# One decoder layer on one core: the sweep's next head asked for in four quarters, and its distance table scaled in four slices

## The chip, the cores and the metric

The kernel runs on one core of one Trainium2 chip. The metric is the device time of one execution in microseconds; for a kernel it is the median over several executions. A core has five engines with instruction streams of their own: TensorE (matrix multiplication, PE in the profile, its weight loads PEld), VectorE (DVE), ScalarE (ACT), GpSimd (POOL) and SyncE (SP, which here only asks for transfers). They meet by semaphores: an instruction waits until a counter has reached a number, and adds to one when it is done. A transfer (DMA) is asked for by an engine's queue, carried out by 16 DMA engines that all queues share, and adds to a semaphore when it has landed.

## The reference

One layer works on 2048 rows of width 1024: a mixer of two groups of heads, a cross-attention to 256 memory rows, and a mixture of experts. The change lies in the second group of the mixer, the differential attention: 4 heads, each with two maps of queries and keys of depth 64 and values of width 128.

```python
def diff_attention(q, k, v, lam):
    slopes = alibi_slopes(h_)
    def block(args):
        t = t0 + jnp.arange(Q_BLOCK)
        dist = (t[:, None] - pos[None, :]).astype(jnp.float32)
        s = jnp.einsum('bhmqd,bhmkd->bhmqk', qb, k).astype(jnp.float32) * scale
        s = s - slopes[None, :, None, None, None] * dist
        s = jnp.where(dist >= 0, s, -jnp.inf)
        p = jax.nn.softmax(s, axis=-1)
        attn = p[:, :, 0] - lam * p[:, :, 1]
        return jnp.einsum('bhqk,bhkd->bhqd', attn.astype(v.dtype), v)
```

The slopes are 1/4, 1/16, 1/64 and 1/256 for the four heads. In the mixer the result goes through an RMS normalisation of each row of a head and a gain.

## The kernel before

The program is a row of phases, each a block in which all engines work: a front and a middle for the first group of heads, then `diff_phase` (called the sweep here), the output projection, the cross-attention, the routing and the experts. Each phase begins when the one before has ended on every engine.

**The sweep's work.** It goes through 64 tiles `n`, 16 for each of 4 heads; a tile is 128 queries against all keys up to them, in 1 to 4 chunks of 512 keys. For each chunk TensorE computes the scores of both maps (`score`, L1379), each as three products, because queries and keys are held as a high and a low part (`qk_hi`, `qk_lo`). VectorE adds the distance table to them and takes the maximum (`bias`, L1304; its inputs are the scores in PSUM and the table in SBUF), ScalarE takes the exponential (L1196). Two tiles later VectorE joins the two maps (`join`, L1318, `scalar_tensor_tensor` with both inputs in SBUF), TensorE transposes the result (`turn`, L1400), ScalarE copies it out (L1204), and TensorE multiplies it with the values (`weigh`, L1412). ScalarE then scales the tile's result and sums its squares (L1211, L1213), POOL finishes it (`finish`, L1171 to L1176: the normalisation in `fin`, which has 2 buffers), and SP stores it to `mixed` (`store`, L1129). Before POOL writes a `fin` buffer it waits until the store of two tiles before has landed.

**The distance table.** `tab` has two buffers of 128x2048. Heads 0 and 1 are made at the start. The next heads' tables are the same numbers with a smaller slope, so when all scores of head `h` have been biased, POOL multiplies its buffer by 1/16 in place for head `h + 2`. That stands in POOL's stream behind the last tile's `finish` of head `h` and ahead of the first tile's of head `h + 1`. VectorE waits for it (`tab_ok`) only at the first tile of head `h + 2`, 16 tiles later.

**The heads' rows.** `qk_hi`, `qk_lo` and `v` have two buffers each. Heads 0 and 1 are loaded at the start. `head(h)` asks for a head in six transfers: for the first 512 rows the high part, the low part and the values (`head_qk(h, 0)`, `head_v(h, 0)`: 512, 512 and 256 KB), then the same for the other 1536 rows (1536, 1536 and 768 KB). SP does this for head 2 behind the store of tile 16 and for head 3 behind that of tile 32, each time after the previous user of the buffers is done (`pv_mm`). They are needed at tile 32 and 48.

**Work taken along.** Between the chunks TensorE folds the weights of the later cross-attention. The parts have kinds: `M` and `K` (memory rows and their keys and values, tiles 7 to 29), `Q` (transposed query weights) and `F` and `V` (folded weights, tiles 31 to 62). Their input chunks `wch` are asked for by ScalarE's queue. An `F` or `V` part is split by ScalarE into a high part (`f_hi`, L1245) and by VectorE into the rest (`f_lo`, L1331), with 2 buffers each, and SP stores both (`store_part`, L1124); ScalarE waits until the store of two parts before has landed. In SP's stream the folded parts of tile `n` stand ahead of the store of tile `n - 4`. None belongs to tiles 16 to 30 or 37 to 39; those of tiles 40 and 41 are the first behind head 3's rows.

Of the kernel before, what the change touches and what calls it, by code (L numbers as in the profile page):

```python
# [26 lines left out]
ALU = mybir.AluOpType  # L27
# [6 lines left out]
SEQ = 2048  # L34
NT = SEQ // P
HEADS = 4
# [916 lines left out]
def diff_phase(nc, c, hi_d, lo_d, vd_d, mixed, mem, w_cq, w_ckv, w_co, wqk_d, wvo_d):  # L953
# [9 lines left out]
    def chunks(i):  # L963
        return (i * P + P + W - 1) // W
# [4 lines left out]
    def first(n):  # L969

        return sum(chunks(j % NT) for j in range(n))
# [28 lines left out]
    def parts_of(n):  # L1000
        return [part for p in range(first(n), first(n + 1)) for part in parts_at(p)]

    def stored_part(part):

        return folded.index(part)
# [41 lines left out]
    with ExitStack() as ctx:  # L1047
# [5 lines left out]
        tab = [sb(f"tab{u}", [P, SEQ]) for u in range(2)]  # L1053
# [23 lines left out]
        tab_ok = sem("tab_ok")  # L1077
# [3 lines left out]
        turned, a_out, pv_mm = sem("turned"), sem("a_out"), sem("pv_mm")  # L1081
# [7 lines left out]
        with nc.Block() as block:  # L1089
            @block.sync  # L1090
            def _(sp):
                BOTH = (slice(0, W), slice(W, SEQ))

                def head_qk(h, part):
                    u, cols = h % 2, BOTH[part]
                    sp.dma_start(qk_hi[u][:, :, cols].bitcast(F32), hi_d[h, :, :, cols]).then_inc(head_in[u][part], 16)
                    sp.dma_start(qk_lo[u][:, :, cols].bitcast(F32), lo_d[h, :, :, cols]).then_inc(head_in[u][part], 16)

                def head_v(h, part):
                    u, cols = h % 2, BOTH[part]  # L1100
                    sp.dma_start(v[u][:, cols.start // P:cols.stop // P, :],
                                 vd_d[cols, h * DV:(h + 1) * DV].rearrange("(t p) d -> p t d", p=P)).then_inc(v_in[u][part], 16)

                def head(h):
                    if h >= 2:
                        sp.wait_ge(pv_mm, first((h - 1) * NT))
                    for part in range(2):
                        head_qk(h, part)
                        head_v(h, part)

                def key_value_chunk(m):
                    sp.dma_start(wch[m % 2][:], kin[:, :, m * P:(m + 1) * P]).then_inc(w_ok[m % 2], 16)

                def store_part(part):
                    x = stored_part(part)
                    kind, h, a, mt = part
                    sp.wait_ge(fold_lo, x + 1)
                    for half, src in ((0, f_hi), (1, f_lo)):
                        src = src[:, x % 2, :].bitcast(F32)
                        if kind == "F":  # L1120
                            dst, src = wqk_d[:, half, 2 * a:2 * a + 2, h * MEM:(h + 1) * MEM], src.rearrange("p (r n) -> p r n", r=2)
                        else:
                            dst = wvo_d[:, half, 2 * h + mt, a * 512:(a + 1) * 512]
                        sp.dma_start(dst, src).then_inc(fo_st[x % 2], 16)  # L1124

                def store(n):
                    h, i = n // NT, n % NT
                    sp.wait_ge(finished, n + 1)
                    sp.dma_start(mixed[i * P:(i + 1) * P, GLA_V + h * DV:GLA_V + (h + 1) * DV],  # L1129
                                 fin[n % 2][:]).then_inc(stored[n % 2], 16)  # L1130

                head_qk(0, 0)
                head_v(0, 0)
                for t in range(MT):
                    sp.dma_start(mem_or_wo[:, t, :], mem[t * P:(t + 1) * P, :]).then_inc(mem_in, 16)
                head_qk(0, 1)
                head_v(0, 1)
                key_value_chunk(0)
                key_value_chunk(1)
                head(1)  # L1140
                for n in range(N + 4):
                    if n < N:
                        for part in parts_of(n):
                            if part in folded:
                                store_part(part)
                    if n >= 4:
                        store(n - 4)
                        if n % NT == 4 and NT < n < (HEADS - 1) * NT:
                            head(n // NT + 1)
                for u in range(2):  # L1150
                    sp.wait_ge(stored[u], 16 * N // 2)
                    sp.wait_ge(fo_st[u], 32 * 16)

            @block.gpsimd
            def _(pool):
                o = Order(pool, pool_step)
                for x in range(SLICES):
                    at = SEQ - (x + 1) * SLICE
                    here = slice(at, at + SLICE)
                    o(pool.iota(tab[1][:, here], [[1, SLICE]], base=at - BACK, channel_multiplier=-1, allow_small_or_imprecise_dtypes=True))  # L1160
                    if x == 0:
                        o(pool.affine_select(out=tab[1][:, here], in_=tab[1][:, here], compare_op=ALU.is_ge, fill=NEG, base=BACK - at,
                                             pattern=[[-1, SLICE]], channel_multiplier=1))
                    pool.tensor_scalar(tab[0][:, here], tab[1][:, here], 0.25 * DQK ** 0.5, None, ALU.mult).then_inc(tab_ok, 1)
                pool.wait_ge(tab_ok, SLICES)
                pool.tensor_scalar(tab[1][:], tab[1][:], 0.0625 * DQK ** 0.5, None, ALU.mult).then_inc(tab_ok, 1)

                def finish(n):
                    u, w = n % 2, n % 3
                    pool.wait_ge(sq_ok, n + 1)  # L1170
                    o(pool.tensor_tensor(ms[w][:], ss[w][:], c.eps[:, 0:1], ALU.add))  # L1171
                    o(pool.tensor_tensor(rs[w][:], ms[w][:], c.half[:, 0:1], ALU.pow))
                    if n >= 2:
                        pool.wait_ge(stored[u], 16 * (n // 2))
                    o(pool.tensor_scalar(fin[u][:], o_sb[w][:], rs[w][:, 0:1], None, ALU.mult))
                    pool.tensor_tensor(fin[u][:], fin[u][:], c.gd[:], ALU.mult).then_inc(finished, 1)  # L1176

                pool.tensor_scalar(gcol[:], c.g_cross[:], DH ** -0.5, None, ALU.mult).then_inc(gcol_ok, 1)
                pool.wait_ge(mem_sum, MT)
                o(pool.tensor_tensor(mms[:], mss[:], c.eps[:, 0:MT], ALU.add))  # L1180
                pool.tensor_tensor(mrs[:], mms[:], c.half[:, 0:MT], ALU.pow).then_inc(mem_rs, 1)
                for h in range(HEADS):
                    for i in range(NT):
                        finish(h * NT + i)
                    if h + 2 < HEADS:
                        pool.wait_ge(biased, 2 * first((h + 1) * NT))
                        pool.tensor_scalar(tab[h % 2][:], tab[h % 2][:], 0.0625, None, ALU.mult).then_inc(tab_ok, 1)

            @block.scalar
            def _(act):  # L1190
# [1363 lines left out]
```

## Time and profile before

| what | us |
|---|---|
| median of 3 executions | 2743.56 |
| lowest and highest of them | 2742.68, 2750.02 |
| the profiled execution | 2745.04 |
| its span, first to last instruction | 2743.0 |

The profile is of one execution. Its span is 2.0 us shorter than that execution's time; all positions below are microseconds from the span's start. The sweep runs from about 715 to about 1226 us. TensorE's clock is granted by the chip, at 2.4 GHz or half of it, and the granted clock of a stretch is its mean as a share of full speed. The ends of matmuls are modelled, and spans on POOL are rough.

### The profile page before, as it was taken

Reading aid. Unit: us, or ns where it says so; the run is one execution under the profiler, and the core shown is the slowest. Engines: PE = TensorE matmul, PEld = TensorE weight load, DVE = VectorE, ACT = ScalarE, POOL = GpSimd, SP = SyncE. Lnnn points to the kernel's source line nnn. Section 1 sums busy time; section 2 is a strip of 40 time slices with the busy share of each in tenths; the row PEclk is TensorE's granted clock in tenths of the full one; section 3 lists DMA queues with packets and bytes.
Section 4 is the critical chain, followed back from the end, with each engine's and each line's share of the span. In section 5 each row is a group of like instructions: output and inputs, shape, how many; then the busy total and the mean of one; then the engine's idle time right before and its main releaser. Section 6 shows DMA issues by size and latency. Waiting matters only on the chain. (4 is left out here: it accounts for less than half of the span.)

```text
span 2743.0 us, 40047 instructions
## 1 busy us (share of the span) xinstructions
PE 2477.3 (90%) x14176; PEld 2081.8 (76%) x14176; DVE 1210.2 (44%) x2171; ACT 969.0 (35%) x1801; POOL 383.6 (14%) x604
## 2 busy tenths in 40 slices
PE   7999879999699989989986999996599999999991
PEld 6888778888588867667875888885488888888871
DVE  4222243333466667753212333333544554545445
ACT  4332221111465667652001222221243443434434
POOL 1000001111322232220000000000011111111123
PEclk9999999999899999999997999997699999999995
DMA  5433245454624241426534221223357576476516
GB/s 198 161 135 120 74 170 175 142 166 141 218 64 130 64 156 62 144 100 243 184 115 161 78 92 61 92 77 115 116 168 235 168 228 212 139 232 200 173 27 245
DMA packets 202279, 396.38 MB, mean 145 GB/s; under 512 B 22288, under 2 KB 100400, under 8 KB 200240
## 3 DMA queue, kind: packets, MB, share of 16 engines
q1 hardware_dynamic: 163568, 345.49, 35.7%
q0 software_dynamic: 13536, 33.58, 5.2%
q10 hardware_dynamic: 25056, 15.73, 2.0%
q8 instruction: 74, 1.21, 0.2%
q14 instruction: 45, 0.37, 0.0%
HBM read 276.77 MB, written 133.69 MB: 150 GB/s over the span
## 5 line engine op out<-in xcount | busy, mean ns | idle before, releaser
L2401 PE MATMUL exp_gups<-exp_wh,exp_xT 128*128 128x512 f32 x624 | 247.7, 397 | 5.1 <-DVE exp_xT L2335 3.9
L2403 PE MATMUL exp_gups<-exp_wh,exp_xT 128*128 128x512 f32 x624 | 244.2, 391 | 0.0
L2402 PE MATMUL exp_gups<-exp_wl,exp_xT 128*128 128x512 f32 x624 | 243.7, 390 | 0.0
L2344 DVE TENSOR_TENSOR exp_wl<-raw,exp_wh 128x1024 fp32r<-128x1024 f32 x184 | 211.7, 1220 | 19.5 <-ACT exp_wh L2288 17.3
L858 PE MATMUL mid_job<-hts,mid_w 128*128 128x256 f32 x1536 | 191.3, 283 | 17.8 <-POOLq L649 10.0
L858 PEld LDWEIGHTS mid_job<-hts,mid_w 128*128 128x128 f32 x1536 | 184.6, 189 | 20.8 <-DVE mid_w L741 10.3
L1602 PE MATMUL cross_sc<-wqk,cross_hT 128*128 128x512 f32 x768 | 185.1, 400 | 2.0 <-DVE cross_hT L1771 2.0
L445 PE MATMUL front_job<-front_w,hts 128*128 128x512 f32 x768 | 184.7, 398 | 2.2 <-DVE hts L355 1.4
L1602 PE MATMUL cross_acc<-cross_wvo,cross_pT 128*128 128x512 f32 x768 | 179.6, 393 | 0.0
L2288 ACT ACTIVATE exp_wh<-raw 128x1024 fp32r<-128x1024 f32 x184 | 177.9, 1054 | 1.6 <-issue 0.6
L1602 PEld LDWEIGHTS cross_sc<-wqk,cross_hT 128*128 128x128 f32 x768 | 145.6, 191 | 35.4 <-DVE cross_hT L1771 2.4
L445 PEld LDWEIGHTS front_job<-front_w,hts 128*128 128x128 f32 x768 | 143.8, 189 | 35.8 <-DVE hts L355 1.8
L1602 PE MATMUL out_acc<-out_w,out_oT 128*128 128x512 f32 x720 | 167.0, 391 | 0.0
L1602 PEld LDWEIGHTS cross_acc<-cross_wvo,cross_pT 128*128 128x128 f32 x768 | 143.6, 189 | 29.7
L1196 ACT ACTIVATE diff_pr<-diff_pr,diff_nmx 128x128 f32<-128x128 f32 (+15 forms) x128 | 152.6, 1192 | 17.6 <-DVE diff_nmx L1304 16.7
L1602 PEld LDWEIGHTS out_acc<-out_w,out_oT 128*128 128x128 f32 x720 | 134.1, 188 | 27.1
L1412 PE MATMUL diff_ops<-diff_v,diff_aT 128*128 128x128 f32 x1088 | 148.8, 277 | 0.4 <-ACT diff_o_sb L1211 0.4
L2401 PEld LDWEIGHTS exp_gups<-exp_wh,exp_xT 128*128 128x128 f32 x624 | 117.7, 189 | 29.1 <-issue 4.3
L2403 PEld LDWEIGHTS exp_gups<-exp_wh,exp_xT 128*128 128x128 f32 x624 | 117.5, 188 | 25.4
L1412 PEld LDWEIGHTS diff_ops<-diff_v,diff_aT 128*128 128x128 f32 x1088 | 136.0, 194 | 0.7 <-issue 0.6
L2402 PEld LDWEIGHTS exp_gups<-exp_wl,exp_xT 128*128 128x128 f32 x624 | 117.7, 189 | 23.6
L2365 DVE TENSOR_TENSOR exp_hid<-exp_sg,exp_gups 128x512 f32<-128x512 f32 x47 | 32.2, 685 | 232.0 <-ACT exp_sg L2301 232.0
(313 smaller groups left out, 4370.4 us busy)
## 6 DMA issues: line engine op xcount, KB each, us to landing
raw<-in_w_e_gate SPq DMA_DIRECT2D x16, 2048.0 KB, 12.0
raw<-in_w_e_up SPq DMA_DIRECT2D x16, 2048.0 KB, 18.0
raw<-in_w_e_down SPq DMA_DIRECT2D x16, 2048.0 KB, 8.0
hl<-hts SPq DMA_DIRECT2D x8, 2048.0 KB, 10.5
hts<-hl SPq DMA_DIRECT2D x7, 2048.0 KB, 10.9
front_xin<-in_x SPq DMA_DIRECT2D x16, 512.0 KB, 5.9
hi_d<-mid_qk_hi SPq DMA_DIRECT2D x32, 256.0 KB, 3.6
lo_d<-mid_qk_lo SPq DMA_DIRECT2D x32, 256.0 KB, 3.6
```

Source lines behind the costliest of these rows:

```text
L445: last = pe.matmul(job[:, j % 4, :], hts[t // 2 % 2][:, a, k, (t % 2) * P:(t % 2 + 1) * P], w[:, b, k, col:col + 512], start=(k == 0 and a ...
L858: last = pe.matmul(job[:, (6 * n + h + h // 2) % 3, m * GT:(m + 1) * GT], w[:, a, k, cols], buffer(n)[:, b, k, :], start=(k == 0 and a == ...
L1196: act.activation(pr[w][m][:, 0:(i + 1) * P], pr[w][m][:, 0:(i + 1) * P], ACT.Exp, scale=-1.0, bias=nmx[w][:, m, chunks(i) - 1:chunks(i)], ...
L1412: last = pe.matmul(ops[:, n % 2, 0:DV], aT[:, g % 4, b, :], v[n // NT % 2][:, t, :], start=(t == 0), stop=(t == i))
L1602: last = pe.matmul(dst, left[:, a, k, :], right[:, b, k, cols], start=(n == 0), stop=(n == len(passes) - 1))
L2288: act.activation(wh[:, cols], raw[:, cols], ACT.Copy).then_inc(s[name], 1)
L2344: dve.tensor_tensor(wl[:, cols], raw[:, cols], wh[:, cols].bitcast(F32), ALU.subtract).then_inc(s[name], 1)
L2365: dve.tensor_tensor(hid[:], sg[:], gups[:, 1, :], ALU.mult).then_inc(s["hid_ok"], 1)
L2401: pe.matmul(dst, left[:, 0, k, :], wh[:, cols], start=first, stop=False)
L2402: pe.matmul(dst, left[:, 0, k, :], wl[:, cols], start=False, stop=False)
L2403: return pe.matmul(dst, left[:, 1, k, :], wh[:, cols], start=False, stop=last)
```

## The change

SP asks for the next head in four pieces: behind the store of the head's first tile the high and low parts of the first 512 rows, behind the second tile's store their values, behind the third's the high and low parts of the other 1536 rows, behind the fourth's their values. POOL scales the table in four slices of 512 columns, one after the other, and signals after the last.

```diff
+                def quarter_of_head(h, x):
+
+                    if x == 0:
+                        sp.wait_ge(pv_mm, first((h - 1) * NT))
+                    (head_qk, head_v)[x % 2](h, x // 2)
...
                     if n >= 4:
                         store(n - 4)
-                        if n % NT == 4 and NT < n < (HEADS - 1) * NT:
-                            head(n // NT + 1)
+                        if n % NT in range(4, 8) and NT < n < (HEADS - 1) * NT:
+                            quarter_of_head(n // NT + 1, n % NT - 4)
...
                         pool.wait_ge(biased, 2 * first((h + 1) * NT))
-                        pool.tensor_scalar(tab[h % 2][:], tab[h % 2][:], 0.0625, None, ALU.mult).then_inc(tab_ok, 1)
+                        for x in range(4):
+                            here = slice(x * SEQ // 4, (x + 1) * SEQ // 4)
+                            last = pool.tensor_scalar(tab[h % 2][:, here], tab[h % 2][:, here], 0.0625, None, ALU.mult)
+                        last.then_inc(tab_ok, 1)
```

The streams of TensorE, VectorE and ScalarE are the same before and after. On SP's queue at head 3, before: the loads of the head (L1096, L1097 and L1101), the stores of finished tiles (L1129, tiles 32 to 36) and of folded parts (L1124).

```order
L1129 DMA mixed<-diff_fin 128x128
L1096 DMA diff_qk_hi<-hi_d 128x2x512
L1097 DMA diff_qk_lo<-lo_d 128x2x512
L1101 DMA diff_v<-vd_d 128x4x128
L1096 DMA diff_qk_hi<-hi_d 128x2x1536
L1097 DMA diff_qk_lo<-lo_d 128x2x1536
L1101 DMA diff_v<-vd_d 128x12x128
L1129 DMA mixed<-diff_fin 128x128 x3
L1124 DMA wqk_d<-diff_f_hi 128x2x256
L1124 DMA wqk_d<-diff_f_lo 128x2x256
L1129 DMA mixed<-diff_fin 128x128
```

The same place after the change, where lines of `store_part` and `store` are six further down:

```order
L1135 DMA mixed<-diff_fin 128x128
L1096 DMA diff_qk_hi<-hi_d 128x2x512
L1097 DMA diff_qk_lo<-lo_d 128x2x512
L1135 DMA mixed<-diff_fin 128x128
L1101 DMA diff_v<-vd_d 128x4x128
L1135 DMA mixed<-diff_fin 128x128
L1096 DMA diff_qk_hi<-hi_d 128x2x1536
L1097 DMA diff_qk_lo<-lo_d 128x2x1536
L1135 DMA mixed<-diff_fin 128x128
L1101 DMA diff_v<-vd_d 128x12x128
L1130 DMA wqk_d<-diff_f_hi 128x2x256
L1130 DMA wqk_d<-diff_f_lo 128x2x256
```

The stores of tiles 33, 34 and 35 have moved in between the loads. The first folded part's two stores stand behind all six loads, as before. At head 2 the same happens with the stores of tiles 17 to 19, and the first folded store stands seven stores behind the last load.

On POOL's stream, before: the last two operations of the last tile of a head, the scaling, and the first two of the next tile.

```order
L1175 TENSOR_SCALAR diff_fin<-diff_o_sb,diff_rs 128x128
L1176 TENSOR_TENSOR diff_fin<-diff_fin,all_gd 128x128
L1187 TENSOR_SCALAR diff_tab<-diff_tab 128x2048
L1171 TENSOR_TENSOR diff_ms<-diff_ss,all_eps 128x1
L1172 TENSOR_TENSOR diff_rs<-diff_ms,all_half 128x1
```

The same place after the change:

```order
L1181 TENSOR_SCALAR diff_fin<-diff_o_sb,diff_rs 128x128
L1182 TENSOR_TENSOR diff_fin<-diff_fin,all_gd 128x128
L1195 TENSOR_SCALAR diff_tab<-diff_tab 128x512 x4
L1177 TENSOR_TENSOR diff_ms<-diff_ss,all_eps 128x1
L1178 TENSOR_TENSOR diff_rs<-diff_ms,all_half 128x1
```

One instruction has become four of a quarter of the columns, at the same place and without a wait between them.

## Rows read from the trace of the kernel before

**Rows 1.** The page's part 1: busy us, share of the span, instructions

```profile
PE 2477.3 (90%) x14176; PEld 2081.8 (76%) x14176; DVE 1210.2 (44%) x2171; ACT 969.0 (35%) x1801; POOL 383.6 (14%) x604
```

**Rows 2.** By stretches: length, each engine's busy us, granted clock, DMA share

```profile
862.00:876.00 14.00, 11.48 (x84) 9.98 (x84) 9.41 (x21) 5.80 (x17) 8.23 (x9) 0.88 0.40 108
...
868.00:870.00 2.00, 2.00 (x12) 2.00 (x11) 1.93 (x7) 0.90 (x3) 1.66 (x5) 0.50 0.00 0
...
876.00:987.00 111.00, 109.46 (x860) 91.11 (x858) 74.99 (x222) 71.76 (x164) 27.88 (x58) 1.00 0.34 106
987.00:1000.00 13.00, 9.12 (x53) 7.01 (x52) 10.09 (x22) 7.47 (x21) 9.09 (x10) 0.74 0.42 132
...
1018.00:1030.00 12.00, 6.88 (x34) 5.50 (x36) 3.23 (x9) 5.89 (x13) 4.65 (x10) 0.72 0.43 148
```

**Rows 3.** Timeline, POOL: start, duration, line, operation, [idle before <- releaser]

```profile
862.77 5.37 POOL L1187 TENSOR_SCALAR diff_tab<-diff_tab 128x2048 f32<-128x2048 f32 x1
...
987.70 5.37 POOL L1187 TENSOR_SCALAR diff_tab<-diff_tab 128x2048 f32<-128x2048 f32 x1
...
1017.62 0.61 POOL L1175 TENSOR_SCALAR diff_fin<-diff_o_sb,diff_rs 128x128 f32<-128x128 f32 x1 [11.12 <-DMA mixed<-diff_fin]
```

**Rows 4.** Timeline of VectorE at the two table scalings

```profile
862.93 4.01 DVE L1318 SCALAR_TENSOR_TENSOR diff_pr<-diff_pr,diff_mixw 128x512 f32<-128x512 f32 x1
...
869.38 0.75 DVE L1318 SCALAR_TENSOR_TENSOR diff_pr<-diff_pr,diff_mixw 128x512 f32<-128x512 f32 x1
...
987.66 4.22 DVE L1318 SCALAR_TENSOR_TENSOR diff_pr<-diff_pr,diff_mixw 128x512 f32<-128x512 f32 x1
```

**Rows 5.** Timeline of TensorE in the sweep, same columns

```profile
763.21 2.02 PE L1429 MATMUL diff_tps<-diff_memT_or_wqT,diff_wch 128*128 128x128 f32 x16 [1.14 <-ACT diff_memT_or_wqT L1232]
...
857.55 1.95 PE L1429 MATMUL diff_tps<-diff_memT_or_wqT,diff_wch 128*128 128x128 f32 x16
...
864.09 0.39 PE L1379 MATMUL diff_sps<-diff_qk_hi,diff_qk_lo 64*128 64x512 f32 x2
867.00 0.66 PE L1400 MATMUL diff_tps<-all_ident,diff_pr 128*128 128x128 f32 x4 [2.52 <-DVE diff_pr L1318]
...
868.05 3.47 PE L1429 MATMUL diff_tps<-diff_memT_or_wqT,diff_wch 128*128 128x128 f32 x16
...
875.05 0.66 PE L1400 MATMUL diff_tps<-all_ident,diff_pr 128*128 128x128 f32 x4
...
991.94 1.11 PE L1400 MATMUL diff_tps<-all_ident,diff_pr 128*128 128x128 f32 x4 [3.88 <-DVE diff_pr L1318]
...
1023.98 1.09 PE L1400 MATMUL diff_tps<-all_ident,diff_pr 128*128 128x128 f32 x4 [5.12 <-DVE diff_f_lo L1331]
```

**Rows 6.** Timeline of SP's queue at the loads of heads 2 and 3

```profile
870.83 0.52 SPq L1096 DMA_DIRECT2D diff_qk_hi<-hi_d  x1
...
873.93 0.89 SPq L1101 DMA_DIRECT2D diff_v<-vd_d  x1
...
995.64 0.52 SPq L1096 DMA_DIRECT2D diff_qk_hi<-hi_d  x1
...
999.50 1.01 SPq L1101 DMA_DIRECT2D diff_v<-vd_d  x1
1000.58 11.09 SPq L1129 DMA_DIRECT2D mixed<-diff_fin  x1
...
1019.64 0.47 SPq L1124 DMA_DIRECT2D wqk_d<-diff_f_lo  x1
```

**Rows 7.** DMA issues: KB, us to landing; reads alike for 868:900 and 993:1025

```profile
diff_v<-vd_d SPq DMA_DIRECT2D x1, 768.0 KB, 17.8
```

**Rows 8.** Timeline of ScalarE at the folded weights, head 3

```profile
1013.15 0.84 ACT L1245 ACTIVATE diff_f_hi<-diff_tps,diff_gcol 128x256 fp32r<-128x256 f32 x2 [0.75 <-PE diff_tps L1438]
1022.09 0.84 ACT L1245 ACTIVATE diff_f_hi<-diff_tps,diff_gcol 128x256 fp32r<-128x256 f32 x2 [8.09 <-issue]
```

**Rows 9.** POOL's groups by line and form, 715:1226: busy, mean ns

```profile
L1164 POOL TENSOR_SCALAR diff_tab<-diff_tab 128x512 f32<-128x512 f32 x4 | 6.0, 1496 | 0.4
```

## The prediction

> **What bounds the kernel now.** I read the page first: TensorE is busy for 90% of the span [rows 1], and the chain that ended last lies in the experts, far behind this change. So the change is worth what it gives back to TensorE inside the sweep, as all that follows starts when the sweep ends. The view by stretches shows where TensorE stands still there [rows 2]: it works for 109.46 of 111 us at full clock between 876 and 987, but for 11.48 of 14 us, 9.12 of 13 and 6.88 of 12 in three short stretches, and in those three the mean granted clock is 0.88, 0.74 and 0.72. I call these places A (about 863), B (about 988) and C (about 1018). The timelines of the engines then say what each of them waits for.
>
> At A and B, POOL's scaling of a table of 128x2048 starts at 862.77 and 987.70 and takes 5.37 us [rows 3]. VectorE's join of 128x512 (L1318), which takes 0.75 us elsewhere, begins within 0.2 us of it and takes 4.01 and 4.22 us [rows 4]. It ends at 866.94 and 991.88; without its own 0.75 it was let go at 866.19 and 991.13, both times 3.43 us after the scaling began. TensorE's transposes need the joined rows, and it resumes at 867.00 and 991.94, after idling 2.52 and 3.88 us [rows 5]. The clock then falls to 0.50 between 868 and 870, 1.2 of 2.4 GHz [rows 2]: the 16 matmuls at 868.05 take 3.47 us where the same 16 take 1.95 at 857.55 [rows 5].
>
> At C the cause is the queue. Head 3's six loads (5.25 MB) are asked for from 995.64 to 1000.5, and the store behind them is held in SP's own queue for 11.09 us [rows 6]. The last load lands 17.8 us after its issue at 999.50, at 1017.3 [rows 7]. POOL waits 11.12 us, until 1017.62, for that store's buffer [rows 3], the next store waits for POOL, and the folded weights' stores (L1124) stand behind it: the second is issued at 1019.64 [rows 6]. ScalarE needs their buffer and stands 8.09 us, until 1022.09 [rows 8]; TensorE idles 5.12 us and runs again at 1023.98, with four transposes taking 1.09 us in place of the 0.66 at 867.00 [rows 5]. Head 2's loads, from 870.83 on [rows 6], have no such stores behind them, and TensorE does not stop there.
>
> **The change, part by part.**
>
> *Four slices, at A.* The nearest row is the 128x512 scaling at the start of the sweep: 1.496 us [rows 9]. Four of these and three gaps of 0.08 us take 6.22 us, 0.85 more than now. The slices have no waits between them, so what lets VectorE in can only be the end of one of them. How long one slice keeps VectorE out is not shown. From below it is its share of 3.43 us, 0.86; from above its whole duration, 1.50. I take 0.88, since twice the block ended well before POOL's row did. The join then ends at 862.77 + 0.88 + 0.75 = 864.40, when TensorE has just finished its scores (the last two begin at 864.09 and take 0.39 [rows 5]). Idle 2.52 becomes about 0.1: 2.4 us back. The clock: 14 us at a mean of 0.88 lost 1.7 us [rows 2], of which I take 1.6 back, since after an idle of 1.14 us the same 16 matmuls took 2.02 us, near full speed [rows 5]. **A gives 4.0 us**; 3.4 if a slice blocks for all of its 1.50 us, 2.4 if the clock falls nevertheless. Later two-input operations of VectorE may meet a later slice, but TensorE has work before it needs the next join: now 8.05 us, from 867.00 to 875.05 [rows 5], without the slow clock's 1.6 still some 6.5 us. Under it those meetings are hidden as long as they stay below about 2 us together; beyond that they cost what exceeds it.
>
> The Trainium skill, SBUF — State Buffer, section Who interferes with whom, says that a VectorE instruction with two SBUF inputs and a GpSimd instruction that reads SBUF share a port, and that the one that comes second is blocked for the whole of the other. The first half agrees with the 4.01 us; the trace gives 3.43 of 5.37 us for the second. By the rule, A would give 3.4 us and the whole sum would be 5.6.
>
> *Four slices, at B.* The same reckoning releases the join at 988.58, it ends at 989.33, and TensorE resumes at 989.4 in place of 991.94, 2.5 us earlier, and with a kept clock some 2.3 us more. I do not add this: 25 us later the same engines reach C, and what ends C is a transfer, not a computation.
>
> *Four quarters, at C.* The quarters are 1, 0.25, 3 and 0.75 MB, each behind one store. The store of tile 33 now stands behind 1 MB only, so POOL's 11.12 us wait goes. But the first folded store that ScalarE needs is issued after tile 35's store and the fourth quarter, so it still stands behind all 5.25 MB. The question is when these have landed. They start behind tile 32's store, which POOL makes after the slices: 0.85 us later than now, plus what VectorE's joins hold up slices (none to 1.2, I take 0.5), so at 995.64 + 1.35 = 997.0. Tile 34's store, behind which the third quarter goes, is now ready before POOL begins to wait at 1017.62 − 11.12 = 1006.5 [rows 3]; ahead by B's 4.8 us that is about 1002, 5 us after the first quarter. As 1.25 MB of 5.25 take 5.0 of the 20.9 us below, the queue hardly runs dry. Loads took 1017.3 − 995.64 = 21.7 us for head 3 and 873.93 + 17.8 − 870.83 = 20.9 for head 2 [rows 6, 7]. I take 20.9, because with B's gain one of ScalarE's weight loads moves ahead of them. They end at 1017.9. What is saved is the detour behind them: now 4.8 us pass from the last load's landing to 1022.09 (POOL, tile 35's store, issue, transfer). With the stores already queued there remains their transfer of 0.5 MB, at the loads' own pace (5.25 MB in 20.9 us) 2.0 us, and issue to landing takes 2.45 today, from 1019.64 to 1022.09. I take 2.0, with half of 2.45 and 2.9 as its ends: ScalarE goes on at 1019.9, **2.2 us earlier**. Bounds: start 0.85 to 2.0 later, 20.0 to 21.7 us of loads, 1.2 to 2.9 after them, so 1017.7 to 1022.2, a gain of 4.4 down to a loss of 0.1. TensorE then idles longer than now, 5.12 + 4.8 − 2.2 = 7.7 us, because it arrives there some 5 us sooner; the slow matmuls after it stay.
>
> *At head 2* the third quarter comes about 9 us later than its rows come now. No folded store waits, the rows are not needed before tile 32, and three buffers lie between POOL and ScalarE. Nothing.
>
> *The sum.* 4.0 + 2.2 = 6.2 us. Against the profiled execution, 2745.04 (span 2743.0 and 2.0 around it), that is 2738.8; that execution lies 1.5 us above the median of 2743.56, against which I predict 2737.4. Its own range is 2.3 to 8.5 us of gain, 2735.0 to 2741.3. One measurement of this kernel tells 0.3%, 8.2 us, from no change, and 6.2 us lies below that.
>
> **The rivals.**
>
> *The folded stores get through early.* If the first 1.25 MB are done before the third quarter is asked for, and the rest flows faster in pieces, the stores land at about 1014 or before. For it: the queue's long hold of 11.09 us [rows 6] goes. Against it: the bytes, and the order behind the fourth quarter, are the same. Then C gives 8 us and more, since B's gain comes through: 12 us with A, 2731.5; with no stall left at C at all, up to 16, 2727.5. It is faster by more than 0.3%.
>
> *POOL does not let go between slices.* If its next slice starts ahead of the waiting join, the block lasts three slices with their gaps and part of the fourth, 3 x 1.58 + 0.88 = 5.6 us in place of 3.43. Then A costs 2.2 us more than now. The place where it decides is the boundary of the first and second slice, 1.5 us after the start. C still gains by the shorter detour, 1.5 us with loads of 21.7 us, so the kernel is slower by 0.7: 2744.3. For it: nothing waits between the slices. Against: at 987.66 and 987.70 the two asked almost together, so a close race is seen, but no row has VectorE waiting over two of POOL's instructions.
>
> *The slices do not matter*, because something else holds the join. Against: both blocks ended 3.43 us after the scaling began, though the joins were issued 0.16 us behind it and 0.04 ahead of it. Then only C's 2.2 us or less remains, 2741.4.
>
> **How the numbers follow.** The forecast gets 0.68, of which 0.08 exceeds 8.2 us by several terms at their good bounds; early stores 0.17; POOL holding on 0.08; no matter 0.03; and 0.04 for a slowdown over 0.3% by something not listed, a weight load of ScalarE caught in the third quarter first of all. Faster 0.25, same 0.69, slower 0.06. To leave out no more than 2 in 10 the range reaches from 2731.0, half of the early stores' case, to 2744.5, which takes in the held join.
>
> **What would show it.** In the profile after: eight slices of about 1.5 us, the joins at A and B at 1.0 to 2.0 us; TensorE's idle before the transposes under 0.7 us at A and 1.4 at B, with the 16 matmuls behind A at about 2 us and the granted clock at 1.00 in both stretches; no long wait of POOL for a store at head 3; ScalarE still idle at C, 10 us or more, ended by a folded store that was queued long before. It is wrong if a join still takes 4 us or more, if the idle at C is under 5 us, or if TensorE stops anew between 876 and 987.

## The result and the profile after

| kernel | median, us | lowest and highest | executions |
|---|---|---|---|
| before | 2743.68 | 2739.43, 2750.02 | 10 |
| after | 2736.68 | 2736.08, 2738.43 | 10 |

The ratio is 0.9973, with a 95% interval from 0.9964 to 0.9981: the changed kernel is faster, by 7.0 us in the medians. That is just under the 0.3%, 8.2 us, that the prediction took as the limit of what one measurement can tell; ten executions of each tell it. The forecast was 2737.4 us, 6.2 us of gain. The profiled execution took 2736.23 us (span 2734.2); so the profiled pair differs by 8.8 us, in time and in span.

Four stretches of the changed kernel follow; they answer to [rows 2] and have the same columns (length, busy us of PE, PEld, DVE, ACT and POOL, granted clock, DMA share, GB/s). The table scalings now start at 862.86 and 984.06.

```profile
862.00:876.00 14.00, 14.00 (x117) 11.99 (x116) 10.08 (x33) 8.02 (x22) 10.39 (x14) 1.00 0.41 116
876.00:984.00 108.00, 105.99 (x831) 88.15 (x831) 72.16 (x214) 70.10 (x160) 26.45 (x56) 1.00 0.35 108
984.00:1000.00 16.00, 15.15 (x114) 11.52 (x111) 14.57 (x44) 13.03 (x34) 13.06 (x18) 1.00 0.61 188
1010.00:1022.00 12.00, 6.08 (x28) 5.19 (x30) 3.29 (x10) 5.88 (x13) 2.17 (x4) 0.72 0.51 168
```

At A, TensorE works for all of the 14 us and at full clock, where it had 11.48 us and 0.88. At B it works for 15.15 of 16 us, also at 1.00 in place of 0.74. At C it still stands still, and the clock still falls.

POOL at the two scalings and at head 3's loads (answers to [rows 3]); the rows of a group of like operations are put together, as x4:

```profile
862.86 6.15 POOL L1195 TENSOR_SCALAR diff_tab<-diff_tab 128x512 f32<-128x512 f32 x4
...
984.06 6.15 POOL L1195 TENSOR_SCALAR diff_tab<-diff_tab 128x512 f32<-128x512 f32 x4
...
1001.28 0.61 POOL L1181 TENSOR_SCALAR diff_fin<-diff_o_sb,diff_rs 128x128 f32<-128x128 f32 x1 [3.02 <-DMA mixed<-diff_fin]
```

VectorE's joins at the two scalings (answer to [rows 4]):

```profile
863.03 0.99 DVE L1327 SCALAR_TENSOR_TENSOR diff_pr<-diff_pr,diff_mixw 128x512 f32<-128x512 f32 x1
...
866.87 0.75 DVE L1327 SCALAR_TENSOR_TENSOR diff_pr<-diff_pr,diff_mixw 128x512 f32<-128x512 f32 x1
...
984.02 1.19 DVE L1327 SCALAR_TENSOR_TENSOR diff_pr<-diff_pr,diff_mixw 128x512 f32<-128x512 f32 x1
```

Without its own 0.75 us the first join was let go at 863.03 + 0.99 − 0.75 = 863.27, 0.41 us after the scaling began; the second 0.40 us after. The join at 866.87 falls into the same four slices and takes no longer than elsewhere. TensorE then (answers to [rows 5]):

```profile
864.50 0.66 PE L1409 MATMUL diff_tps<-all_ident,diff_pr 128*128 128x128 f32 x4
865.44 1.95 PE L1438 MATMUL diff_tps<-diff_memT_or_wqT,diff_wch 128*128 128x128 f32 x16
...
870.92 0.66 PE L1409 MATMUL diff_tps<-all_ident,diff_pr 128*128 128x128 f32 x4
...
895.14 2.02 PE L1438 MATMUL diff_tps<-diff_memT_or_wqT,diff_wch 128*128 128x128 f32 x16 [0.70 <-ACT diff_aT L1213]
...
985.27 0.66 PE L1409 MATMUL diff_tps<-all_ident,diff_pr 128*128 128x128 f32 x4 [0.85 <-DVE diff_pr L1327]
...
1015.92 1.09 PE L1409 MATMUL diff_tps<-all_ident,diff_pr 128*128 128x128 f32 x4 [6.25 <-DVE diff_f_lo L1340]
```

There is no idle time left before the transposes at A, and the 16 matmuls behind them take 1.95 in place of 3.47 us. At B 0.85 us of 3.88 is left. At 895.14 a small new idle time of 0.70 us appears. At C TensorE stands for 6.25 us, 1.1 longer than before.

SP's queue at head 3's loads, the landing of the last load (KB, us from issue to landing), and ScalarE's high parts (answer to [rows 6 to 8]):

```profile
992.79 0.52 SPq L1096 DMA_DIRECT2D diff_qk_hi<-hi_d  x1
...
995.39 0.65 SPq L1101 DMA_DIRECT2D diff_v<-vd_d  x1
...
997.42 0.52 SPq L1096 DMA_DIRECT2D diff_qk_hi<-hi_d  x1
...
1002.82 0.43 SPq L1101 DMA_DIRECT2D diff_v<-vd_d  x1
1003.30 4.19 SPq L1130 DMA_DIRECT2D wqk_d<-diff_f_hi  x1
```

```profile
diff_v<-vd_d SPq DMA_DIRECT2D x1, 768.0 KB, 9.8
```

```profile
1003.96 0.84 ACT L1254 ACTIVATE diff_f_hi<-diff_tps,diff_gcol 128x256 fp32r<-128x256 f32 x2 [0.74 <-PE diff_tps L1447]
1014.03 0.84 ACT L1254 ACTIVATE diff_f_hi<-diff_tps,diff_gcol 128x256 fp32r<-128x256 f32 x2 [9.23 <-issue]
```

The four pieces are asked for at 992.79, 995.39, 997.42 and 1002.82. The folded store (L1130) goes to the queue right behind the last, 1.5 us before ScalarE begins to wait for it (1014.03 − 9.23 = 1004.80), and is held there for 4.19 us. The last load lands at 1002.82 + 9.8 = 1012.6. The folded store has a second half (`f_lo`, also L1130), asked for at 1007.54 and landed 6.4 us later, at 1013.9; ScalarE waits for both halves and goes on at 1014.03.

**Where the 8.8 us come from.** *A:* the next transposes began 875.05 − 862.77 = 12.28 us after the scaling before, and 870.92 − 862.86 = 8.06 after: 4.2 us. *Between A and B:* from scaling to scaling it is 124.93 us before and 121.20 after, 3.7; 0.5 us of A's gain is lost on the way. That is the 0.70 us at 895.14 (the same matmuls, at 898.86 in the kernel before, had no idle time ahead of them), less 0.23 us that the kernel before idled ahead of another group and the changed one does not. *C:* from the second scaling to ScalarE's going on it is 1022.09 − 987.70 = 34.39 us before and 1014.03 − 984.06 = 29.97 after: 4.4 us. Together 8.1. The remaining 0.7 us lies behind C (1720.9 us from there to the last instruction before, 1720.2 after) and was not traced to a place.

### The profile page after: what moved, and what is told of

Its sections match the earlier page's. It is cut to its first block and busy times, and to the rows that moved or that the text cites. A ratio compares the mean times of both kernels' runs of the same rounds, so it can differ in the third digit from the quotient of the medians.

```text
span 2734.2 us, 40053 instructions
## 1 busy us (share of the span) xinstructions
PE 2474.3 (90%) x14176; PEld 2081.4 (76%) x14176; DVE 1204.3 (44%) x2171; ACT 967.7 (35%) x1801; POOL 384.3 (14%) x610
```

## The experiments

Eight kernels ran. Where a kernel was timed in several rounds its ratio is to runs of the kernel before on the same chip; the three on slice lengths gave one time each, which is only of use for their rows. All compute the whole layer.

**Slices alone.** The kernel before with only the scaling changed.

```diff
-                        pool.tensor_scalar(tab[h % 2][:], tab[h % 2][:], 0.0625, None, ALU.mult).then_inc(tab_ok, 1)
+                        for x in range(4):
+                            here = slice(x * SEQ // 4, (x + 1) * SEQ // 4)
+                            last = pool.tensor_scalar(tab[h % 2][:, here], tab[h % 2][:, here], 0.0625, None, ALU.mult)
+                        last.then_inc(tab_ok, 1)
```

> Four slices of the table, the six loads asked for in one go as before. My theory (two gains that add: the slices give back the stall at the two scalings, the quarters shorten the detour of the folded stores behind head 3's loads, and what the slices win at the second scaling is lost again at that stall): joins at the scalings of about 1.0 and 1.2 us instead of 4.0 and 4.2, some 4.2 us won at the first, and nothing behind the second, because ScalarE's wait for the folded store ends at the same distance from the second scaling as before (34.4 us, 0.5 less or more) and becomes about 12 us long in place of 8.1. Together about 4 us faster, 2739 to 2740. Rival (the quarters do it all, the slices do nothing to the time): no difference, 2743 to 2744. Second rival (what the slices win at both places comes through): 8 us or more faster, 2735 or less.

Measured: 2738.02 us (11 executions, 2735.52 to 2741.29), ratio 0.9977 with an interval from 0.9968 to 0.9986, so 5.5 us less than its own 2743.53 of before. Its joins and the place C, on VectorE, POOL, ScalarE and TensorE:

```profile
860.89 0.99 DVE L1321 SCALAR_TENSOR_TENSOR diff_pr<-diff_pr,diff_mixw 128x512 f32<-128x512 f32 x1
...
980.93 1.20 DVE L1321 SCALAR_TENSOR_TENSOR diff_pr<-diff_pr,diff_mixw 128x512 f32<-128x512 f32 x1
```

```profile
980.97 6.16 POOL L1189 TENSOR_SCALAR diff_tab<-diff_tab 128x512 f32<-128x512 f32 x4
...
1009.57 0.61 POOL L1175 TENSOR_SCALAR diff_fin<-diff_o_sb,diff_rs 128x128 f32<-128x128 f32 x1 [14.40 <-DMA mixed<-diff_fin]
```

```profile
1014.02 0.84 ACT L1248 ACTIVATE diff_f_hi<-diff_tps,diff_gcol 128x256 fp32r<-128x256 f32 x2 [12.30 <-issue]
```

```profile
1015.91 1.09 PE L1403 MATMUL diff_tps<-all_ident,diff_pr 128*128 128x128 f32 x4 [9.34 <-DVE diff_f_lo L1334]
```

The joins are as short as in the changed kernel, so the slices need nothing else. At C the loads in one go set POOL back by 14.40 us, and TensorE stands for 9.34 us: of B's gain only 34.39 − (1014.02 − 980.97 = 33.05) = 1.3 us come through, where at most 0.5 was expected. The slices alone thus give 5.5 us where the whole change gives 7.0; the intervals of the two ratios overlap, so the times do not show that the quarters add anything. That they do rests on the traces, where C is 3.1 us shorter with them (29.97 against 33.05) and head 2 0.5 us longer.

**Quarters alone.** The changed kernel with the whole scaling put back (the same lines the other way round).

> The six loads in four quarters, the table scaled in one instruction as before. My theory: both joins stay at 4.0 and 4.2 us, with TensorE idle 2.5 and 3.9 us and the slow clock behind them; ScalarE goes on at head 3's folded store 29 to 31 us after the second scaling began, in place of 34.4, so 3.4 to 5.2 us faster there, less up to 0.5 us at head 2 where a weight chunk is caught behind the large quarter: 2738.5 to 2740.5. Rival (the quarters change nothing, the whole gain is from the slices): 2743 to 2744.

Measured: 2742.70 us (11 executions, 2741.62 to 2745.60), ratio 1.0 with an interval from 0.9991 to 1.0009. It missed what was expected by 2.2 us and more, and lies 0.3 us below the rival by which the quarters change nothing. SP's queue at head 3, the landing of the last load, ScalarE at C, and TensorE at head 2:

```profile
994.60 0.52 SPq L1096 DMA_DIRECT2D diff_qk_hi<-hi_d  x1
...
1004.59 0.52 SPq L1096 DMA_DIRECT2D diff_qk_hi<-hi_d  x1
...
1006.90 0.54 SPq L1101 DMA_DIRECT2D diff_v<-vd_d  x1
```

```profile
diff_v<-vd_d SPq DMA_DIRECT2D x1, 768.0 KB, 12.6
```

```profile
1020.88 0.84 ACT L1251 ACTIVATE diff_f_hi<-diff_tps,diff_gcol 128x256 fp32r<-128x256 f32 x2 [8.38 <-issue]
```

```profile
897.74 2.02 PE L1435 MATMUL diff_tps<-diff_memT_or_wqT,diff_wch 128*128 128x128 f32 x16 [0.72 <-ACT diff_aT L1210]
```

The third quarter is asked for 10.0 us after the first, against 4.6 in the changed kernel, because tile 34's store comes that much later when the join and TensorE stand still at B. The 1.25 MB ahead of it do not last that long. Of two stretches of this kernel the first shows the gap and the second the flow behind it, in the last two columns (DMA share, GB/s):

```profile
1004.00:1006.00 2.00, 2.00 (x10) 1.44 (x8) 1.93 (x6) 0.33 (x2) 1.78 (x4) 1.00 0.32 73
...
1008.00:1010.00 2.00, 2.00 (x16) 1.56 (x16) 1.22 (x3) 1.97 (x7) 0.55 (x2) 1.00 0.98 344
```

So the loads end at 1006.90 + 12.6 = 1019.5, 24.9 us after their first issue, against 19.8 in the changed kernel, and ScalarE goes on 1020.88 − 986.67 (this kernel's second scaling) = 34.2 us after the scaling, not the 29 to 31 that were expected and hardly earlier than the 34.39 in the kernel before. The quarters pay at C only when the slices bring the stores between them early. The 0.72 us at 897.74 also shows whose the small new idle time at head 2 is: it comes with the quarters, and the kernel with slices alone has none there.

**Five portions that leave room.** Slices as in the change, and the loads of a head cut so that the big ones do not stand together: the first 512 rows' high and low parts behind the head's first store, their values behind the second, the other rows' high parts behind the third, low parts behind the fifth, values behind the seventh.

```diff
-                def quarter_of_head(h, x):
+                def piece_of_head(h, x):
...
-                    (head_qk, head_v)[x % 2](h, x // 2)
+                        head_qk(h, 0)
+                    elif x == 1:
+                        head_v(h, 0)
+                    elif x in (2, 4):
+                        u, cols = h % 2, BOTH[1]
+                        dst, src = (qk_hi, hi_d) if x == 2 else (qk_lo, lo_d)
+                        sp.dma_start(dst[u][:, :, cols].bitcast(F32), src[h, :, :, cols]).then_inc(head_in[u][1], 16)
+                    elif x == 6:
+                        head_v(h, 1)
...
-                        if n % NT in range(4, 8) and NT < n < (HEADS - 1) * NT:
-                            quarter_of_head(n // NT + 1, n % NT - 4)
+                        if n % NT in range(4, 11) and NT < n < (HEADS - 1) * NT:
+                            piece_of_head(n // NT + 1, n % NT - 4)
```

> Four slices as in the changed kernel, but the six loads of a head go out in five portions over seven tiles' stores (1 MB behind the first, 0.25 behind the second, 1.5 behind the third, 1.5 behind the fifth, 0.75 behind the seventh), so that the folded stores of tiles 40 and 41 have at most one portion ahead of them. The bytes are the same. My theory (the remaining stall is the order on SP's queue: the folded store stands behind all of the loads): ScalarE's wait of 9.2 us and TensorE's idle of 6.25 us at head 3 go to less than 1.5 us, the clock stays at full speed behind it, and the weight chunk at head 2 is no longer late: 7 to 9 us faster than the changed kernel, 2727.5 to 2730. Rival (the stall is the bandwidth of so many bytes in so short a time, wherever they stand in the queue): at least 4 us of idle remain, 2733 to 2737.

Measured: 2726.41 us (5 executions, 2724.49 to 2728.37), ratio 0.9936 with an interval from 0.9922 to 0.9950: faster than both kernels, and a little better than expected. TensorE and ScalarE at C, and SP's queue there:

```profile
1008.19 0.63 PE L1417 MATMUL diff_tps<-all_ident,diff_pr 128*128 128x128 f32 x4 [0.74 <-DVE diff_f_lo L1348]
```

```profile
1006.30 0.84 ACT L1262 ACTIVATE diff_f_hi<-diff_tps,diff_gcol 128x256 fp32r<-128x256 f32 x2 [3.71 <-issue]
```

```profile
995.21 0.52 SPq L1121 DMA_DIRECT2D diff_qk_hi<-hi_d  x1
1000.21 0.32 SPq L1143 DMA_DIRECT2D mixed<-diff_fin  x1
1000.58 0.43 SPq L1138 DMA_DIRECT2D wqk_d<-diff_f_hi  x1
...
1002.73 1.56 SPq L1121 DMA_DIRECT2D diff_qk_lo<-lo_d  x1
```

The folded store goes out at 1000.58, ahead of the low parts and the values, and is held for 0.43 us instead of 4.19. TensorE's stall at C shrinks from 6.25 to 0.74 us. ScalarE still waits 3.71 us, where less than 1.5 was expected, but TensorE has work meanwhile. With the same bytes to load, C's time went when the folded store no longer stood behind all of them. The portions change two things at once, the place of the store and how closely the loads follow each other; these two were not tried apart.

**The same portions with the whole scaling.**

```diff
-                        for x in range(4):
-                            here = slice(x * SEQ // 4, (x + 1) * SEQ // 4)
-                            last = pool.tensor_scalar(tab[h % 2][:, here], tab[h % 2][:, here], 0.0625, None, ALU.mult)
-                        last.then_inc(tab_ok, 1)
+                        pool.tensor_scalar(tab[h % 2][:], tab[h % 2][:], 0.0625, None, ALU.mult).then_inc(tab_ok, 1)
```

> The loads in five portions over seven tiles' stores, as in the run before that spread them, but the table scaled in one instruction. My theory (what the slices win at the second scaling was hidden by the stall behind head 3's loads, and counts in full once that stall is gone): joins of 4.0 and 4.2 us again, TensorE idle 2.5 and 3.9 us with the slow clock behind both, ScalarE's wait for the folded store below 2 us; 4.2 us lost at the first scaling and 5 to 6 at the second against the spread loads with slices (2726.4), so 2735 to 2737. Rival (the slices at the second scaling win nothing of their own, only the first counts): 2730 to 2731.

Measured: 2736.50 us (6 executions, 2735.57 to 2737.68), ratio 0.9968 with an interval from 0.9957 to 0.9980, as expected. TensorE at B, and the stretch at C:

```profile
989.12 1.12 PE L1414 MATMUL diff_tps<-all_ident,diff_pr 128*128 128x128 f32 x4 [3.89 <-DVE diff_pr L1332]
```

```profile
1010.00:1022.00 12.00, 11.75 (x81) 9.07 (x80) 9.83 (x28) 7.83 (x17) 1.83 (x4) 1.00 0.83 261
```

B's stall is back in full, C's is gone, though the DMA engines are busier there than at C before and after the change (a share of 0.83 against 0.43 and 0.51). Each kernel against its own before, the portions give 17.1 us with slices (2743.53 − 2726.41) and 7.8 without (2744.34 − 2736.50), so the slices are now worth 9.3 us, where they are worth 5.5 with the loads in one go and 6.2 with the quarters (7.0 with them, less the 2743.53 − 2742.70 = 0.8 of the quarters alone). This is where B's gain goes: with a stall at C most of it is spent waiting there, without one it stays.

**The second scaling alone in slices.** The kernel before, where head 0's scaling stays whole and only head 1's is sliced.

```diff
-                        pool.tensor_scalar(tab[h % 2][:], tab[h % 2][:], 0.0625, None, ALU.mult).then_inc(tab_ok, 1)
+                        for x in range((1, 4)[h]):
+                            size = (SEQ, SEQ // 4)[h]
+                            here = slice(x * size, (x + 1) * size)
+                            last = pool.tensor_scalar(tab[h % 2][:, here], tab[h % 2][:, here], 0.0625, None, ALU.mult)
+                        last.then_inc(tab_ok, 1)
```

> The kernel before, with only the second scaling in four slices: the loads go out in one go and the first scaling is whole. My theory: TensorE's idle at the second scaling goes from 3.9 to 0.9 us and its clock stays up, but the 4.8 us are lost again at the folded store, whose wait grows from 8.1 to about 12 us; from the start of that scaling to TensorE's running on at the folded store 35 to 36.3 us, as in the kernel with slices at both and 36.3 before. So 0 to 1.5 us faster, 2742 to 2743.5, no difference that can be told. Rival (each scaling is worth half of what both slices give, 5.5 us): 2740 to 2741 or less.

Measured: 2743.09 us (12 executions, 2739.29 to 2745.10), ratio 0.9992 with an interval from 0.9984 to 1.0001. ScalarE at C:

```profile
1020.12 0.84 ACT L1249 ACTIVATE diff_f_hi<-diff_tps,diff_gcol 128x256 fp32r<-128x256 f32 x2 [12.33 <-issue]
```

The second scaling starts at 987.04 and ScalarE goes on 33.1 us later, 1.3 less than before: B alone brings 1.3 us in the medians as well (2744.34 − 2743.09), too little to be told from nothing by this interval. The first scaling is then the other 4.2 of the slices' 5.5 us.

**How long a slice keeps VectorE out.** Three kernels cut the scalings of the changed kernel otherwise: 2 x 1024 columns for the first and 8 x 256 for the second; then 1536 + 512 and 1280 + 768; then 1152 + 896 and 1792 + 256. The edit of the first and of the second (the third has 1152 and 1792 for `cut`):

```diff
-                        for x in range(4):
-                            here = slice(x * SEQ // 4, (x + 1) * SEQ // 4)
+                        for x in range((2, 8)[h]):
+                            size = (1024, 256)[h]
+                            here = slice(x * size, (x + 1) * size)
```

```diff
-                        for x in range(4):
-                            here = slice(x * SEQ // 4, (x + 1) * SEQ // 4)
+                        for x in range(2):
+                            cut = (1536, 1280)[h]
+                            here = slice(x * cut, (cut, SEQ)[x])
```

> As the changed kernel, but the first scaling in two slices of 1024 columns and the second in eight of 256, to read how long one instruction of POOL keeps VectorE's join out: 3.43 us for 2048 columns, 0.40 for 512 in the traces so far. If the block grows in a straight line through these two (1.97 ns a column less 0.6 us): about 1.4 us at 1024 and nothing at 256, joins of 2.0 and 0.8 us. If it is a fixed share of the instruction's duration, as I assumed in the prediction: 1.7 and 0.4 us. If VectorE gets in only at the end of a slice: 2.7 and 0.8 us.

> As the changed kernel, but the first scaling in slices of 1536 and 512 columns, the second in 1280 and 768, to see where the block of VectorE's join leaves the line that 256, 512 and 1024 columns drew (let go 0.20, 0.41 and 0.84 us after the instruction began, 0.8 ns a column), since 2048 columns took 3.43 us, twice the line. If the line breaks above 1024: let go at about 2.6 and 2.1 us, joins of 3.2 and 2.9. If it holds up to some length beyond: 1.25 and 1.05 us, joins of 1.85 and 1.85.

> The changed kernel with the first scaling cut into 1152 + 896 columns and the second into 1792 + 256; one look for the joins only, no verdict from its single time. Measured so far from the start of a scaling to the join's release (its end less 0.75): 0.20 for 256 columns, 0.41 for 512, 0.84 for 1024, 2.79 for 1280, 3.01 for 1536, 3.43 for 2048. Theory: POOL works in pieces of up to 1024 columns and lets VectorE in when it has read its last piece, 0.82 ns a column into it; every full piece before that counts with its whole 2.52 ns a column. Then 1152 gives 1024 x 2.52 + 128 x 0.82 = 2.69 us and 1792 gives 2.58 + 768 x 0.82 = 3.21 us; the joins take about 3.3 and 4.0 us. Rival one, above 1024 columns the block is a share of the whole (3.43 us per 2048): 1.93 and 3.00 us. Rival two, the block lasts as long as the first instruction: 3.1 and 4.7 us.

The joins and the scalings beside them, of the first of the three, then of the second, then of the third (a row of POOL carries the shape of its first slice):

```profile
863.32 1.42 DVE L1328 SCALAR_TENSOR_TENSOR diff_pr<-diff_pr,diff_mixw 128x512 f32<-128x512 f32 x1
...
984.23 0.98 DVE L1328 SCALAR_TENSOR_TENSOR diff_pr<-diff_pr,diff_mixw 128x512 f32<-128x512 f32 x1
```

```profile
867.43 3.59 DVE L1328 SCALAR_TENSOR_TENSOR diff_pr<-diff_pr,diff_mixw 128x512 f32<-128x512 f32 x1
...
990.66 3.58 DVE L1328 SCALAR_TENSOR_TENSOR diff_pr<-diff_pr,diff_mixw 128x512 f32<-128x512 f32 x1
```

```profile
867.26 5.65 POOL L1196 TENSOR_SCALAR diff_tab<-diff_tab 128x1536 f32<-128x1536 f32 x2
...
990.70 5.65 POOL L1196 TENSOR_SCALAR diff_tab<-diff_tab 128x1280 f32<-128x1280 f32 x2
```

```profile
861.37 3.27 DVE L1328 SCALAR_TENSOR_TENSOR diff_pr<-diff_pr,diff_mixw 128x512 f32<-128x512 f32 x1
...
984.11 4.00 DVE L1328 SCALAR_TENSOR_TENSOR diff_pr<-diff_pr,diff_mixw 128x512 f32<-128x512 f32 x1
```

```profile
861.20 5.75 POOL L1196 TENSOR_SCALAR diff_tab<-diff_tab 128x1152 f32<-128x1152 f32 x2
984.15 5.64 POOL L1196 TENSOR_SCALAR diff_tab<-diff_tab 128x1792 f32<-128x1792 f32 x2
```

The release of the join after the scaling's start is worked out for each as for the changed kernel (the join's start and duration, less 0.75, less POOL's start; the first kernel's scalings start at 863.15 and 984.26):

| columns of the first slice | 256 | 512 | 1024 | 1152 | 1280 | 1536 | 1792 | 2048 |
|---|---|---|---|---|---|---|---|---|
| release after its start, us | 0.20 | 0.41 | 0.84 | 2.69 | 2.79 | 3.01 | 3.21 | 3.43 |
| the slice's own duration, us | 0.85 | 1.49 | 2.77 | 3.13 | 3.45 | 4.09 | 4.73 | 5.37 |

Up to 1024 columns it is 0.82 ns a column. Between 1024 and 1152 it jumps, and from there on it rises by 0.82 ns a column again. None of the expectations for the first of these kernels held. For the second the break above 1024 columns came as its theory said, but neither of the two numbers did (2.6 and 2.1 us expected, 3.01 and 2.79 measured). The two rows of the third were expected at 2.69 and 3.21 us from a theory made out of the other six and came out so, while its rivals did not (1.93 and 3.00 for a fixed share, 3.1 and 4.7 for the whole slice): the scaling behaves as if it went through its columns in pieces of up to 1024, each taking 2.52 ns a column, and let VectorE in once a third of its last piece's time was over. That it is done in such pieces is inferred from these times, not seen; each length has one join behind it, 512 and 2048 columns several.

The first and the third of these kernels took 2737.29 and 2739.83 us in their one execution, the second 2747.57 us, above the 2744.34 of before. Its trace places most of it: 4.4 us lie ahead of the first scaling (867.26 against 862.86), in phases that the edit does not touch; the long first slices bring back both stalls, so that from scaling to scaling it is 123.44 in place of 121.20 us and from the second to ScalarE's going on (1024.94) 34.24 in place of 29.97. With 1280 columns ahead of the join, C gains nothing, as with the quarters alone. With one execution the cause of the 4.4 us stays open.

## Why the prediction was right, and where it was not

**A held.** Predicted 4.0 us, measured 4.2 at the place. Its steps: no idle time left where 0.1 was forecast, the 16 matmuls at 1.95 where 2.02 was taken, the clock kept. The slice's block was mis-sized, 0.88 us taken and 0.41 measured, outside the bounds of 0.86 and 1.50: the lower one took a quarter of 3.43 us for a slice of a quarter of the columns, and the block is not in proportion. The step behind it was wrong too: the prediction held that only the end of a slice can let VectorE in, but the first join was done at 864.02, while the first slice of 1.49 us ran until 864.35. It changed nothing here, because TensorE had other work until its transposes at 864.50, which follow without idle time. The first scaling's 4.2 us of the slices' gain say the same.

The rule of the Trainium skill, SBUF — State Buffer, section Who interferes with whom, that the second of the two engines is blocked for the whole of the other's instruction, does not agree with these rows: the join was released at 0.41 of 1.49 us, 0.84 of 2.77 and 3.43 of 5.37. That a join beside the start of a scaling is held up at all agrees with every one of them. But the hold ends inside the slice: the join at 866.87 began inside the third slice (from 865.97) and took its usual 0.75 us, and the four slices together took 6.15 us, no more than the 6.22 that the prediction made of four lone ones.

**B held, and a little more.** The forecast was that its gain of about 4.8 us would be spent at C. TensorE reached C 25.61 us after the second scaling's start (1015.92 − 6.25 − 984.06) in place of 31.16, 5.5 us earlier, and stood there 1.1 us longer. Slices in the second scaling alone, worth 1.3 us, and the slices' 9.3 us once C is free, show that B's gain is real and that C takes most of it.

**C was mis-sized.** Predicted 2.2 us, measured 4.4, the upper end of its bounds. The chain of steps was as told; three terms of it came out better. The first load was asked for 8.73 us after the scaling's start where 9.3 was taken (997.0 − 987.7), 0.6 better: the four slices took 6.15 us, so no join held any of them up. The loads took 1012.6 − 992.8 = 19.8 us where 20.9 was taken, 1.1 better and 0.2 below the lower bound. The folded store's second half landed and let ScalarE go on 1.4 us behind them where 2.0 was taken, 0.6 better. Together 2.3, which makes up the difference. (The six transfers are 5120 KB, which the prediction took as 5.25 MB in its sums and as 5 in its four quarters; that moves its 2.0 us by 0.1.) The lower bound of 20.0 us for the loads had no row behind it. With C shorter, ScalarE stood for 9.23 us and not the "10 us or more" that the prediction named as a sign, and TensorE for 6.25 and not 7.7.

**A cost stood outside the sum.** The 0.5 us lost at 895.14 is a weight load of ScalarE caught behind the third quarter of head 2's rows. It is asked for at 881.86, and lands 13.2 us later, at 895.06, where its landing took 7.3 us before (KB, us from issue to landing):

```profile
diff_wch<-in_w_ckv ACTq DMA_DIRECT2D x1, 512.0 KB, 13.2
```

The prediction named such a load among the slowdowns and priced it at nothing; quarters alone show it too (0.72), slices alone and the five portions do not. The sentence "At head 2 ... Nothing" was wrong by this much, and a sign that the prediction gave for its being wrong, that TensorE stops anew between 876 and 987, came true here.

**The sum.** In the trace A, the weight load and C make 4.2 − 0.5 + 4.4 = 8.1 us of the 8.8; the medians say 7.0, where 6.2 was forecast. The two errors at C and at head 2 have opposite signs, and the medians lie closer to the forecast than the traced terms do: that the number came within 0.8 us is in part luck, with C's 2.2 us out by as much again.

**The rivals.** That POOL does not let go between slices fell with the first join (0.99 us). That the slices do not matter fell with the slices alone (5.5 us). That the stores get through early did not happen in this change: the folded store was held behind all the loads, and C gave 4.4 and not 8 us. It happens when the loads are cut so that the store stands ahead of the last 2.25 MB of them, and then the whole gain is 17.1 us (2743.53 − 2726.41), close to the "up to 16" that the rival gave for no stall at C.

**What the prediction did not see.** The quarters do not pay by themselves. It counted C's 2.2 us to them, with the third quarter asked for 5 us after the first "ahead by B's 4.8 us"; it was 4.6. Without the slices it is 10.0, the DMA share falls to 0.32 in between, and nothing that can be told is left of the gain. The condition stood in the working, but not its consequence for the two edits taken apart.

## What to carry to other kernels

A small store that another engine waits for should not be queued behind megabytes of loads that nobody needs yet: in this kernel cutting the loads helped most where the store came to stand between the pieces, and otherwise only where the pieces followed each other before the queue ran dry. A gain ahead of a stall that a transfer ends is spent in that stall, so its worth shows only when the stall is taken away as well. Where POOL's long pass over a table meets VectorE's operations with two inputs in SBUF, pass over it in slices and measure the block at two or three lengths before scaling it from one.

## What the runs showed of the hardware

How long POOL's scaling kept VectorE's join out was not in proportion to its length: 0.20 to 0.84 us for 256 to 1024 columns, 0.82 ns each, and 2.69 us for 1152. A first slice of 1024 columns let the join through 1.85 us sooner than one of 1152. In the changed kernel the first join was done at 864.02, before its slice was at 864.35, and a later join that began inside a slice took its usual 0.75 us; the four slices took 6.15 us together. In every kernel whose rows are shown for the second scaling, the join began 0.03 to 0.04 us before the scaling by the trace, and it was still the join that was held up.

The issue of a small store was held on SP for 0.4 to 11 us, according to what was queued ahead of it: 11.09 us behind the loads in one go [rows 6], 4.19 behind the quarters, 0.43 with room between the portions.
